# Token differences and decode's loads placed later; the first norm's affine part done in half rows during the paired projections

## The edit

Six parts are changed together. (1) The four token differences are started by VectorE after all low parts of x are done, in pieces between later jobs. (2) GpSimd's loads for decode: the compression weights, the mLSTM states and the norm's weights are issued after `scratch_free`, at the first side step; the pages and the table stay early, and the table no longer waits for `columns_free`. (3) The last block of the pairs is turned two jobs earlier. (4) The norm's affine part: 18 pieces of half rows (128 x 512) are loaded from `xn_dram` into the buffer that later holds the gates, multiplied by VectorE, added to by GpSimd and stored back, three pieces in each of the first six pairs. (5) The output projection has no affine part, and none of its two broadcast loads. (6) The residual has two buffers, not three.

```diff
-XRES = 3
+XRES = 2
@@ early_loads (GpSimd)
         for n in range(NP):
             pool.dma_start(b["kcv_pages"][:, n, :], ...)
-        columns_free()
-        pool.dma_start(b["w_cmp"][0:HD], io["nsa_w_ck"][0].rearrange("p d e -> d p e")).then_inc(s["wc_loaded"], 16)
-        pool.dma_start(b["w_cmp"][HD:P], io["nsa_w_cv"][0].rearrange("p d e -> d p e")).then_inc(s["wc_loaded"], 16)
         pool.dma_start(b["dec_table"][:, :], io["table"][:, SPLITS[1]:TABLE_W]).then_inc(s["dtab_loaded"], 16)
-        (mem, m_bh, m_hb and norm_wd: 11 loads)
@@ side, GpSimd
         yield "turn_cmp0"
-        pool.wait_ge(s["ptab_loaded"], 16)
+        (w_cmp: 2 loads)
         nc.gpsimd.memset(b["mv_tok"]...)
         for n in range(NP):
             pool.dma_start(b["logf_pages"][:, n, :], ...)
+        (mem, m_bh, m_hb and norm_wd: 11 loads)
@@ project
+    T_AFTER = {4: T_1, 6: T_2, 7: T_4, 9: T_3}
+    for i in range(2 * NT):
+        pieces_at[at[(FIRST_PAIR + 2 * (i // 3), ("P1", "P2", "P4")[i % 3])]] = i
-            turns_after[end[x] + g + (3 if in_pair(x) and (x - FIRST_PAIR) % 2 else 1)].append((zb, g))
+            turns_after[end[x] + g + (3 if in_pair(x) and (x - FIRST_PAIR) % 2 and x < AFTER - 1 else 1)].append((zb, g))
@@ SyncE, at job j
+                if j in pieces_at:
+                    i = pieces_at[j]
+                    if i:
+                        store_piece(i - 1)      # waits for row_done
+                    load_piece(i)               # waits for the store of piece i - 2
@@ VectorE
+            def differences(j):
+                if j == 3:
+                    dve.wait_ge(s["x_lo_done"], 3 * KD)
+                    (T_1: three operations)
+                if j == 5:
+                    (T_2: two operations, low part of T_1)
+                if j == 6:
+                    (T_4: two operations, low part of T_2)
+                if j == 7:
+                    (low part of T_4)
+                if j == 9:
+                    (low part of T_3)
-            moving = differences()
-            next(moving)                        # waited for 2 * KD only, ahead of all jobs
+            def row_scale(i):
+                dve.wait_ge(s["ln_rows_loaded"], 32 * (i // NT + 1))
+                dve.wait_ge(s[f"row_loaded{i % 2}"], 16 * (i // 2 + 1))
+                nc.vector.tensor_tensor(x, x, b["ln_rows"][0:r, 0, :], ALU.mult).then_inc(s["row_scaled"], 1)
             for j, (x, role) in enumerate(jobs):
+                if j - 1 in pieces_at:
+                    row_scale(pieces_at[j - 1])
@@ GpSimd, in the loop over the pairs
                 nc.gpsimd.tensor_tensor(total, raw_of("A21", x), raw_of("A22", x), ALU.add)
+                if FIRST_PAIR < x <= FIRST_PAIR + 12:
+                    row_affine(3 * (x - FIRST_PAIR - 2) // 2 + 2)
                 nc.gpsimd.tensor_tensor(other, raw_of("A11", x), raw_of("A21", x), ALU.subtract)
                 nc.gpsimd.tensor_tensor(total, total, raw_of("A11", x), ALU.subtract)
+                if x < FIRST_PAIR + 12:
+                    row_affine(3 * (x - FIRST_PAIR) // 2)
                 nc.gpsimd.tensor_tensor(total, raw_of("A12", x), total, ALU.subtract)
+                if x < FIRST_PAIR + 12:
+                    row_affine(3 * (x - FIRST_PAIR) // 2 + 1)
@@ mix_and_route
-            sp.dma_start(b["ln_in"][:, 0, :], io["ln_in_w"].partition_broadcast(P)).then_inc(s["ln_in_loaded"], 16)
-            sp.dma_start(b["ln_in"][:, 1, :], io["ln_in_b"].partition_broadcast(P)).then_inc(s["ln_in_loaded"], 16)
-                nc.gpsimd.tensor_tensor(x_of(t), x_of(t), b["ln_in"][0:r, 0, :], ALU.mult).then_inc(s["res_scaled"], 1)
-                nc.gpsimd.tensor_tensor(x_of(t), x_of(t), b["ln_in"][0:r, 1, :], ALU.add).then_inc(s["res_normed"], 1)
```

More of the change, by code:

```diff
@@ L317, in side_programs, with early_loads @@
     page_of = lambda eng, n: eng.value_load(b["page_table"][0:1, n:n + 1], min_val=0, max_val=io["cache_nsa"].shape[1] - 1)
-    def early_loads(pool, columns_free):
+    def early_loads(pool):
         pool.dma_start(b["page_table"][:, :], io["page_table"].rearrange("b (o p) -> o (b p)", o=1)).then_inc(s["ptab_loaded"], 16)
@@ L400, in gpsimd @@
         yield "turn_cmp0"
-        pool.wait_ge(s["ptab_loaded"], 16)
+        pool.dma_start(b["w_cmp"][0:HD], io["nsa_w_ck"][0].rearrange("p d e -> d p e")).then_inc(s["wc_loaded"], 16)
+        pool.dma_start(b["w_cmp"][HD:P], io["nsa_w_cv"][0].rearrange("p d e -> d p e")).then_inc(s["wc_loaded"], 16)
         nc.gpsimd.memset(b["mv_tok"][:, :, :].rearrange("p j (h d) -> p (j h) d", d=VW1)[:, :, HD:VW1], 1.0).then_inc(s["ones_set"], 1)
@@ L404, in gpsimd @@
             pool.dma_start(b["logf_pages"][:, n, :], io["cache_fox_logf"][0, bass.ds(page_of(pool, n), 1)].rearrange("o p h -> (o p) h")).then_inc(s["logf_loaded"], 16)
+        with nc.allow_non_contiguous_dma(reason="small states"):
+            for kt in range(2):
+                for hh in range(2):
+                    h = 2 * kt + hh
+                    pool.dma_start(b["mem"][hh * HD:(hh + 1) * HD, kt, :, 0:HD], io["state_mlstm_c"][0, :, h].rearrange("b d e -> d b e")).then_inc(s["mem_loaded"], 16)
+                    pool.dma_start(b["mem"][hh * HD:(hh + 1) * HD, kt, :, HD], io["state_mlstm_n"][0, :, h].rearrange("b d -> d b")).then_inc(s["mem_loaded"], 16)
+            pool.dma_start(b["m_bh"][:, :], io["state_mlstm_m"][0]).then_inc(s["mem_loaded"], 16)
+            pool.dma_start(b["m_hb"][:, :], io["state_mlstm_m"][0].rearrange("b h -> h b")).then_inc(s["mem_loaded"], 16)
+        pool.dma_start(b["norm_wd"][:, :], io["mlstm_norm_w"][0].partition_broadcast(P)).then_inc(s["nwd_loaded"], 16)
         yield "state0"
@@ L1079, in project @@
         ["const_loaded", "tables_loaded", "ln_cols_loaded", "stats_done", "mv_done", "ve_done", "rstd_done", "xhat_done", "xhat_stored", "xt_psum", "x_full_done", "x_hi_done", "x_lo_done",
-         "t_step", "t_full", "t3_step", "t3_full", "t_hi_done", "t_lo_done", "bias_loaded", "bias_scaled", "sum_done", "w_hi_done", "w_lo_done", "mm_done", "act_read", "dve_read", "mo_done",
+         "ln_rows_loaded", "row_scaled", "row_done", "t_step", "t_full", "t3_step", "t3_full", "t_hi_done", "t_lo_done", "bias_loaded", "bias_scaled", "sum_done", "w_hi_done", "w_lo_done", "mm_done", "act_read", "dve_read", "mo_done",
          "turned", "turn_copied", "new_copied", "dec_out"]
-        + [f"x_loaded{i}" for i in range(NT)] + [f"w_loaded{i}" for i in range(RAW)]
+        + [f"x_loaded{i}" for i in range(NT)] + [f"row_loaded{i}" for i in range(2)] + [f"row_stored{i}" for i in range(2)] + [f"w_loaded{i}" for i in range(RAW)]
         + [f"feat_stored{i}" for i in range(FS)] + [f"tok_stored{i}" for i in range(2)] + [f"sig_stored{i}" for i in range(SIG)])
@@ L1092, in project @@
     with ExitStack() as first:
-        put(first, dict(t_parts=[P, 4, 2, HK, W3], x_full=[P, XF, W3], feat=[P, FS, T], tok=[P, 2, PT, P], w_sum=[P, 2, HK, P], u_sum=[P, 2, W3]))
+        put(first, dict(t_parts=[P, 4, 2, HK, W3], ln_rows=[P, 2, D // 2]))
+    with ExitStack() as first:
+        put(first, dict(t_place=[P, 4, 2, HK, W3], x_full=[P, XF, W3], feat=[P, FS, T], tok=[P, 2, PT, P], w_sum=[P, 2, HK, P], u_sum=[P, 2, W3]))
     ss = {n: nc.alloc_semaphore(f"side_{n}") for n in SIDE_SEMS}
@@ L1104, in project @@
     name = lambda x: ZBLOCKS[x][0] if x < NZ else "gate"
+    row_piece = lambda i: b["sig"][:, :, :].rearrange("p s c -> p (s c)")[:, i % 2 * (D // 2):(i % 2 + 1) * (D // 2)]
+    row_place = lambda i: (i % NT, slice(i // NT * (D // 2), (i // NT + 1) * (D // 2)))
+    pieces_at = {}
     block_of = {zb: x for x, zb in enumerate(ZBLOCKS)}
@@ L1204, in project @@
             if g == 2:
-                outputs_after[j + 1] = zb
+                outputs_after.setdefault(j + 1, []).append(zb)
     turn_at = {x: n for n, x in enumerate(turns)}
@@ L1325, in store_features, with load_piece, store_piece @@
                     sp.dma_start(k.f_dram[FEAT[ZBLOCKS[x]]], b["feat"][:, x % FS, 0:SEQ]).then_inc(s[f"feat_stored{x % FS}"], 16)
+            def load_piece(i):
+                t, c = row_place(i)
+                if i % NT == 0:
+                    if i:
+                        sp.wait_ge(s["row_done"], i)
+                    else:
+                        sp.wait_ge(s["x_lo_done"], 3 * KD)
+                    sp.dma_start(b["ln_rows"][:, 0, :], io["ln_in_w"][c].partition_broadcast(P)).then_inc(s["ln_rows_loaded"], 16)
+                    sp.dma_start(b["ln_rows"][:, 1, :], io["ln_in_b"][c].partition_broadcast(P)).then_inc(s["ln_rows_loaded"], 16)
+                if i == 0:
+                    sp.wait_ge(s["xhat_stored"], 16 * NT)
+                if i >= 2:
+                    sp.wait_ge(s[f"row_stored{i % 2}"], 16 * (i // 2))
+                sp.dma_start(row_piece(i)[0:rows(t), :], k.xn_dram[t * P:t * P + rows(t), c]).then_inc(s[f"row_loaded{i % 2}"], 16)
+            def store_piece(i):
+                t, c = row_place(i)
```

(107 more changed lines are left out.)

## What the kernel has to compute

```python
xp = _layer_norm(x_prompt, ln_in_w, ln_in_b)            # (x - mu) * rsqrt(var + eps) * w + b
xs = _layer_norm(x_sample, ln_in_w, ln_in_b)
z = x @ w_in + b_in                                      # D_MODEL = 1024, all mixers' columns
...
kc = _nsa_compress(rows[:, :, 0], w_ck)                  # blocks of 64 tokens; decode too
(c, n, m), h = _mlstm_chunk((s_c, s_n, s_m), ...)        # decode: stored states
...
proj = jnp.einsum('blmc,mcd->blmd', br, w_branch)
y = jnp.einsum('blmd,blmd->bld', gates, proj)
mix = y @ w_out
xp = _layer_norm(alpha * xp + mix, ln1_w, ln1_b)         # the residual is the affine x
xp = _layer_norm(alpha * xp + _moe(xp, ...), ln2_w, ln2_b)
```

## The kernel as it stood

| what | value |
|---|---|
| time, median of 3 runs | 1507.58 us |
| profiled execution | 1511.38 us, span 1508.7 us |
| mean granted TensorE clock | 0.952 |
| TensorE busy | 1361.1 us (90%) |
| VectorE, ScalarE, GpSimd busy | 698.4, 535.1, 461.8 us |
| DMA | 228.29 MB, mean 151 GB/s |

### Profiler output for the unedited kernel

How to read it: one execution, slowest core, us unless ns; L and a number is a source line. 1 busy time by engine, 2 the same in 40 slices (tenths; PEclk the granted TensorE clock), 3 DMA queues, 4 the chain that set the end, 5 groups by cost and what they waited for, 6 DMA issues and landing times. The chain is left out here.

```text
span 1508.7 us, 23886 instructions
## 1 busy us (share of the span) xinstructions
PE 1361.1 (90%) x8843; PEld 1172.7 (78%) x8843; DVE 698.4 (46%) x1688; ACT 535.1 (35%) x1002; POOL 461.8 (31%) x504
## 2 busy tenths in 40 slices
PE   4899999959999999988899978969996899999985
PEld 3799999959898889965666657958876688888852
DVE  6844434311332324014677657875774233333326
ACT  5532232221122222116546656530002244343336
POOL 5821221231202000001434214645453232232217
PEclk9999999989999999988999998989995999999998
DMA  8225333385524323956004018762116788878955
GB/s 276 70 56 172 104 110 115 112 191 127 175 72 120 98 64 87 136 181 137 1 2 157 19 38 264 236 228 72 69 50 176 220 279 273 271 254 277 330 221 213
DMA packets 188979, 228.29 MB, mean 151 GB/s; under 512 B 47622, under 2 KB 157318, under 8 KB 187502
## 3 DMA queue, kind: packets, MB, share of 16 engines
q1 hardware_dynamic: 176286, 186.25, 41.1%
q0 software_dynamic: 12592, 40.71, 8.8%
HBM read 167.89 MB, written 60.19 MB: 151 GB/s over the span
## 5 line engine op out<-in xcount | busy, mean ns | idle before, releaser
L1406 PE MATMUL psum<-proj_x_hi,proj_w_hi 128*128 128x362 f32 (+1 forms) x672 | 231.1, 344 | 8.3 <-POOL proj_x_lo L1752 6.0
L1406 PE MATMUL psum<-proj_x_lo,proj_w_hi 128*128 128x362 f32 (+1 forms) x672 | 222.2, 331 | 0.0
L1406 PE MATMUL psum<-proj_x_hi,proj_w_lo 128*128 128x362 f32 (+1 forms) x672 | 222.1, 330 | 0.0
L1600 DVE TENSOR_TENSOR proj_w_lo<-proj_w_raw,proj_w_hi 128x1024 fp32r<-128x1024 f32 (+1 forms) x52 | 54.2, 1048 | 188.0 <-ACT proj_w_hi L1477 188.0
L1406 PEld LDWEIGHTS psum<-proj_x_hi,proj_w_hi 128*128 128x128 f32 x672 | 128.4, 191 | 15.9 <-POOL proj_x_lo L1752 8.5
L1511 ACT ACTIVATE proj_sig<-psum,proj_bias 128x362 f32<-128x362 f32 (+1 forms) x72 | 40.3, 564 | 264.9 <-PE psum L1406 224.5
L1406 PEld LDWEIGHTS psum<-proj_x_lo,proj_w_hi 128*128 128x128 f32 x672 | 128.8, 192 | 0.0
L1406 PEld LDWEIGHTS psum<-proj_x_hi,proj_w_lo 128*128 128x128 f32 x672 | 128.3, 191 | 0.0
L3171 PEld LDWEIGHTS psum<-moe_xgt,expert_gate_w 128*128 128x128 f32 x512 | 85.0, 193 | 13.2 <-issue 13.2
L3171 PE MATMUL psum<-moe_xgt,expert_gate_w 128*128 128x192 f32 x512 | 91.9, 334 | 0.7 <-ACT moe_xgt L3217 0.7
L3171 PE MATMUL psum<-moe_xgt,expert_up_w 128*128 128x192 f32 x512 | 88.4, 326 | 0.0
(11 more groups left out here) (540 smaller groups left out, 3051.7 us busy)
## 6 DMA issues: line engine op xcount, KB each, us to landing
proj_w_raw<-in_w_in SPq DMA_DIRECT2D x43, 512.0 KB, 4.4
expert_gate_w<-in_moe_w_gate SPq DMA_DIRECT2D x16, 1024.0 KB, 5.7
expert_up_w<-in_moe_w_up SPq DMA_DIRECT2D x16, 1024.0 KB, 11.3
expert_down_w<-in_moe_w_down SPq DMA_DIRECT2D x16, 1024.0 KB, 8.4
merge_sig<-gate_scratch SPq DMA_DIRECT2D x24, 544.0 KB, 3.9
gate_scratch<-proj_sig SPq DMA_DIRECT2D x48, 181.0 KB, 2.1
feature_scratch<-proj_feat SPq DMA_DIRECT2D x13, 512.0 KB, 2.9
token_scratch<-proj_tok SPq DMA_DIRECT2D x10, 512.0 KB, 5.2
```

The source lines that it names most:

```text
L1406: mm = nc.tensor.matmul(k.ps[bank[j]][:, 0:w], b[wt][:, slot + kk // HK, kk % HK, :], b[xx][:, kk, a0:a0 + w], start=(kk == 0 and i == 0), ...
L1600: nc.vector.tensor_tensor(lo, raw, hi, ALU.subtract).then_inc(s["w_lo_done"], 1)
```

## Timing with the edit

New time over old: 1.0332, so slower.

The changed kernel takes 1561.74 us (median of 4 runs, 1558.41 to 1569.06), against 1511.44 us for the kernel before in the same session. The ratio is 1.0332, 95% interval 1.0265 to 1.0399: slower by 3.3%. The profiled execution took 1558.54 us, its span is 1556.9 us.

A forecast was written before the change was run, and what follows sets the result against it. TensorE was taken to bound the kernel nearly everywhere, with three holes to shrink: 8 (start) + 15 (side work) + 7 (output projection) - 3 (pairs) = 27 us off 1507.6, so 1481 us, range 1467 to 1496.

The forecast's parts named there:

- The pairs, charged with 3 us in all: Pairs: GpSimd's fourth sum and the weight reload wait for a piece's landing and VectorE's multiply; mostly hidden, 3 us lost.
- The way to the other side: Pieces hold SyncE, VectorE, GpSimd in order: TensorE loses 5 us in each of six pairs, compression weights 10 more; about 1517.
- The start, taken as a gain of 8 us: Kernel start: TensorE no longer waits for x's last eight low parts; 6 us of wait plus 2 of clock gained.
- the 1.4 estimated: Start: GpSimd's time for each of x's last eight low parts with the differences moved behind them, against about 2.3 us.
- the 6.0 us of TensorE's waits: Start: TensorE's wait for the last eight low parts of x, which GpSimd forms while VectorE computes the token differences.
- Decode's side work, taken as a gain of 15 us: Start of side work: TensorE's 17.6 us wait shrinks with weights and states behind the last token store; 15 us gained.
- The first half: Side work: moving weights and states behind the last token store frees VectorE, held from 307.20 until 332.71 us.
- the 4 us given back: Side work: cost charged because the moved weights must land before the compression steps, some 15 us on.
- The output projection, taken as a gain of 7 us: Its start: 6.1 us wait for low weights goes with the first norm's affine part and two broadcasts; 7 us, clock included.

## Review

### Why the prediction was wrong

The main cause of the result is the order in which the pieces of the first norm's affine part stand on the engines, three of them in each of the first six pairs of projection blocks. With the change these pairs last 58.4 us longer (220.0 instead of 161.6 us between the first and the last copy of u_sum, which ScalarE makes once per pair), and the kernel 1561.74 us. With the very same loads, multiplies, adds and stores placed later in each engine's order it takes 1504.68 us and the pairs 161.6 us. VectorE stood 71.2 us for pieces in flight, GpSimd added a piece ahead of sums that ScalarE needed, and SyncE issued the next piece's load only behind a weight reload that waited for such a sum. Of the 58.4 us TensorE stood idle for 39.6 and needed 18.8 more for the same matmuls, at a granted clock of 0.91 instead of 1.00. The prediction gave slower by over 1% a chance of 0.03.

- **The pairs, charged with 3 us in all: the step that failed.** The prediction named the path (GpSimd's fourth weight sum and the weight reload behind it wait for a piece's landing and VectorE's multiply) and said that most of it should hide. No number stood behind that, and the pairs lost 58.4 us. The waits form a loop, three rounds to a pair, and each round has the landing in it: the second piece of the second pair was issued at 138.35 us and multiplied at 143.35, and the next one could be issued only at 151.53. The pair lasted 36.2 us. The way to the other side that the prediction did name, 5 us in each of six pairs, was the right mechanism at half its size (9.7 us).
- **What does not cost.** With the transfers alone the kernel took 1501.82 us; with the arithmetic alone, at the same places, 1499.88; without any of it 1500.15. Neither 9 MB more of transfers nor VectorE and GpSimd side by side cost the pairs anything measurable. All the work, placed later, left the pairs at 161.6 us and cost the kernel 1504.68 - 1500.15 = 4.5 us, all of it outside them. With GpSimd's adds alone moved behind the sums it took 1531.79 us, and the pairs 192.4: 27.6 of the 58.4 us came back with the held sums. The other 30.8 go with VectorE's standing for landings and SyncE's order together, and no run divides them.
- **The start, taken as a gain of 8 us: a loss of 2.1 us.** The token differences moved behind GpSimd's last eight low parts of x, and those did end 9.7 us sooner (about 0.9 us each when alone, better than the 1.4 estimated). Of the 6.0 us of TensorE's waits that the prediction took for these eight, 1.2 belong to earlier ones, near 26 to 29 us, and stand in the changed kernel too. The step that failed is that the moved differences were given no price at their new place. There they meet GpSimd's own difference and take 4.9 us instead of 1.75, ahead of the low weights that TensorE needs next. It stood 9.73 us and restarted at a granted clock of 0.50. The Trainium skill ("SBUF — State Buffer", section "SBUF: two separate sides") says that a VectorE operation with two inputs in SBUF and a GpSimd operation that reads SBUF hold a shared port pair in turn, each for its whole duration. The trace agrees: VectorE's 1.75 us alone and GpSimd's 3.47 us alone add up to 5.2 us, and 4.86 to 5.06 were measured. With the first difference moved one job further, in the kernel without pieces, the time stayed where it was (ratio to the kernel before 0.9895 against 0.9898): that hole shrank from 9.6 to 1.8 us, and another of 6.2 us opened at 78 to 84 us, behind ScalarE and a full VectorE.
- **Decode's side work, taken as a gain of 15 us: 1.7 us lost in that stage.** The first half was right: the last token store lands in 4.4 us instead of 25.3, and VectorE begins the side work at 368.99 us, 24.0 us after the first gate eviction instead of 48.2. The step that failed is the 4 us given back, which counted the compression weights alone. A block of projection weights of 512 KB takes 23.2 us to land beside the same loads (24.5 before, when the wait for the store hid it): ScalarE stood 10.9 us for it, so that TensorE's hole is 9.7 us instead of 17.6. When the side sums are made, the stage is 8 us ahead. The compression then waits not for its weights but for a feature load that takes 20.3 us to land instead of 8.1, and at its last matmul the stage is 5.7 us ahead. By the last gate it is 1.7 us behind: of the 7.4 us lost from there, 2.7 are idle time of TensorE (its waits for low weights are 4.7 us against 2.3 before) and 4.7 longer busy time for the same 1938 matmuls, at a granted clock of 0.98 instead of 0.99; what lowers the clock there stays open. The same stage took 372.3 to 373.9 us in the three kernels measured without the pieces' transfers, 377.5 to 379.9 in the three others with them, and 377.0 before. Each is one profiled execution. So the stage is 3 to 5 us shorter than before where no pieces are transferred, and not where they are; why, with the transfers done before the stage begins, is not known.
- **The output projection, taken as a gain of 7 us for the norm's affine part gone from it: 8.5 us.** This step held. Its low weights, up to 3.387 us each beside GpSimd's affine part before, take at most 1.226 us, as the row below shows, and the stretch from first to last matmul with mix_w_hi falls from 126.7 to 118.2 us. Two residual buffers instead of three opened no hole.
- **Outside the sum:** from the output projection's last such matmul to the end it is 5.6 us less, in code that the change does not touch. 4.4 us of it is one wait of TensorE for the first gather of x, 7.1 before and 2.7 after. That wait was 3.5 us without the pieces and 8.4 with all pieces and the same work later, so it varies from kernel to kernel without a cause that these runs show.

The low weights of the output projection after (ns, least, median, most; first and last start us):

```profile
L2757 DVE TENSOR_TENSOR mix_w_lo<-pre_w_raw,mix_w_hi x7: 1216/1226/1226, 1059.9 to 1069.1; 128x1024 fp32r<-128x1024 f32 x7
```

Without the pieces the other terms together gave the 1.0% that the kernel without pieces gained (1500.15 against 1515.02 us, 14.9 us), half of the 30 us that the prediction added up for them.

### What to carry to other kernels

When work is added to engines that have idle time, follow what stands behind it in each engine's order, and add up the whole round of waits, the transfer's landing included, against the time of one iteration; slack that covers each wait alone does not cover three rounds in a row. Issue the load well ahead, place the operation that uses it where the data has certainly landed, and put it behind, not ahead of, what others wait for: here that was 57 us at equal work. And give moved work a price at its new place, with what runs beside it there.

### What was not expected of the hardware

- VectorE's 128x1536 differences took 4.86 to 5.06 us beside GpSimd and 1.75 us alone; of GpSimd's own, at the same time, two took 4.85 and 4.81 us instead of 3.47 alone. A 128x64 VectorE copy took 0.18 us alone in the changed kernel and 3.48 us while GpSimd worked on its difference, in the kernel before and, as the row shows, in the kernel without pieces with its first difference one job later:

```profile
61.66 3.48 DVE L1691 COPY new_nq_t<-proj_feat 128x64 f32<-128x64 f32 x1
```

- A 512 KB store landed in 4.4 us or in 25.3, and one feature load of 512 KB in 8.1 us before and 20.3 after, with other large loads under way; moving those loads moved the delay from one transfer to another.
- The clock followed TensorE's holes in the pairs: 0.87 to 0.92 in the windows from 122 to 188 us where it had been 1.00, so in this stretch the holes cost more than their own length. TensorE's busy time over the kernel rose from 1361.1 to 1379.8 us for the same 8843 matmuls.
